# Own columns laid out by the host and modulated step by step, in a decoder layer on eight cores

**Trace summary.** The page is one execution under the profiler, slowest core; times in us unless marked ns, Lnnn a source line. Parts: engine busy times, 40 slices in busy tenths (PEclk is TensorE's granted clock), DMA queues, the critical chain, the costliest instruction groups (busy, mean ns, idle before and its releaser), DMA issues.

```text
span 541.1 us, 6480 instructions; the slowest of 8 cores (534.2 to 541.1 us)
## 1 busy us (share of the span) xinstructions
PE 480.6 (89%) x2312; PEld 378.8 (70%) x2312; DVE 430.1 (79%) x620; ACT 271.0 (50%) x365; POOL 113.3 (21%) x56
## 2 busy tenths in 40 slices
PE   4737778999999948997999999999999999999993
PEld 1536567787777737785888876777888998678661
DVE  3879946978889995777798989869988897776494
ACT  3843323242333724555666365555646556755473
POOL 0036626967787700000000000000000000000001
PEclk9978879999999979998999999999989999999998
DMA  8999949979999789999999899988877989966841
GB/s 221 330 307 308 306 141 329 314 268 332 324 324 305 254 223 307 326 326 296 284 326 318 275 313 321 286 278 289 278 249 260 337 266 323 341 236 217 254 161 40
DMA packets 46842, 151.44 MB, mean 280 GB/s; under 512 B 5472, under 2 KB 6512, under 8 KB 46103
## 3 DMA queue, kind: packets, MB, share of 16 engines
q1 hardware_dynamic: 46745, 151.00, 86.4%
q0 software_dynamic: 32, 0.01, 0.0%
q10 hardware_dynamic: 32, 0.01, 0.0%
HBM read 150.46 MB, written 0.55 MB: 279 GB/s over the span
## 4 chain that ended last, share of the span: by engine, by line
PE 57%; DMA 16%; DVE 12%; POOL 6%; ACT 4%; issue 3%; SPq 1%; DVEq 0%; ACTq 0%
DMA w_raw<-stream 11%; PE bank L567 11%; PE bank L569 10%; PE bank L568 10%; PE bank L573 6%; PE bank L574 6%; DMA xo<-x_own 5%; DVE w_lo L1085 4%; POOL w_lo L1433 4%; DVE w_raw L1139 3%; ACT w_hi L903 2%; PE bank L623 2%; PE bank L626 2%; PE bank L629 2%; POOL h_lo L1438 2%
## 5 line engine op out<-in xcount | busy, mean ns | idle before, releaser
L903 ACT ACTIVATE w_hi<-w_raw 128x1024 fp32r<-128x1024 f32 (+7 forms) x209 | 187.1, 921 | 178.6 <-DMA w_raw<-stream 108.7
L1085 DVE TENSOR_TENSOR w_lo<-w_raw,w_hi 128x1024 fp32r<-128x1024 f32 (+3 forms) x176 | 184.7, 1077 | 40.0 <-ACT w_hi L903 39.1
L1433 POOL TENSOR_TENSOR w_lo<-w_raw,w_hi 128x896 fp32r<-128x896 f32 (+7 forms) x33 | 78.1, 2372 | 62.2 <-ACT w_hi L903 62.2
L567 PE MATMUL bank<-w_hi,h_hi 128*128 128x512 f32 (+1 forms) x192 | 71.4, 372 | 9.7 <-DVE w_lo L1085 9.6
L1448 POOL TENSOR_TENSOR fin<-fin,x_again 64x512 f32<-64x512 f32 x1 | 1.7, 1726 | 344.7 <-ACT fin L1070 344.7
L569 PE MATMUL bank<-w_hi,h_lo 128*128 128x512 f32 (+1 forms) x192 | 69.2, 360 | 0.0
L568 PE MATMUL bank<-w_lo,h_hi 128*128 128x512 f32 (+1 forms) x192 | 69.1, 360 | 0.0
L573 PE MATMUL bank<-w_hi,own 128*128 128x512 f32 (+2 forms) x144 | 56.4, 398 | 3.3 <-DVE w_lo L1085 3.3
L567 PE MATMUL bank<-h_hi,w_hi 128*128 128x512 f32 x112 | 45.5, 406 | 13.4 <-ACT xo_T L942 6.6
L574 PE MATMUL bank<-w_lo,own 128*128 128x512 f32 (+2 forms) x144 | 53.3, 377 | 0.0
L1139 DVE CUSTOM_DVE_ANT_0 w_raw<-w_raw,c_bc,b 128x1024 f32<-128x1024 f32 x16 | 31.1, 1941 | 22.8 <-DMA w_raw<-stream 22.8
(11 more groups left out here) (215 smaller groups left out, 791.1 us busy)
## 6 DMA issues: line engine op xcount, KB each, us to landing
w_raw<-stream SPq DMA_DIRECT2D x225, 512.0 KB, 7.6
w_raw<-stream SPq DMA_DIRECT2D x34, 256.0 KB, 6.9
w_raw<-stream SPq DMA_DIRECT2D x17, 448.0 KB, 6.1
x_sb<-x SPq DMA_DIRECT2D x4, 1024.0 KB, 12.1
w_raw<-stream SPq DMA_DIRECT2D x9, 320.0 KB, 6.5
w_raw<-stream SPq DMA_DIRECT2D x8, 274.0 KB, 5.5
w_raw<-stream SPq DMA_DIRECT2D x8, 262.0 KB, 6.0
bias_t<-t_rows SPq DMA_DIRECT2D x6, 128.0 KB, 6.5
```

Source lines behind the costliest of these rows:

```text
L567: pe.matmul(dst, a_hi, b_hi, start=first, stop=False)
L903: act.activation(split(w)[0], raw(w), ACT.Copy).then_inc(hi_done, 1)
L1085: dve.tensor_tensor(lo, raw(w), hi.bitcast(F32), ALU.subtract).then_inc(lo_done, 1)
L1433: pool.tensor_tensor(lo, raw(w), hi.bitcast(F32), ALU.subtract).then_inc(pool_lo, 1)
```

**Timings so far.**

| what | before |
|---|---|
| time, median of 3 runs | 545.06 us (540.57 to 546.34) |
| profiled execution | 542.88 us; its span, from first to last instruction of the slowest core, 541.1 us |
| spans of the eight cores | 534.2 to 541.1 us, mean granted clock 0.961 to 0.973 |
| busy | PE 480.6 us (89%), DVE 430.1 (79%), ACT 271.0 (50%), POOL 113.3 (21%) |
| DMA | 151.44 MB, mean 280 GB/s |
| one ada unit on DVE (L1139) | 1.95 us |
| modulation of the own columns (L1196, L1197) | 3.07 + 2.23 us, at 175.7 and 178.8 us |
| first x load issued | 2.48 us; the four small loads ahead of it from 0.75 us |

**Task.**

```python
mod = silu(c) @ w_ada[l] + b_ada[l]
shift, scale, gate = jnp.split(mod, 3, axis=-1)
h = _rms_norm(x, pre_norm[l]) * (1.0 + scale[:, None]) + shift[:, None]
proj = h @ w_in[l]           # 2048 columns in, then split in 18 parts
y_a = _short_conv(...)       # gated convolution, 3 taps
y_f = _forgetting_attention(...)
y_n = _native_sparse_attention(...)
y = jnp.concatenate([y_a * silu(z_a), y_f * silu(z_f), y_n * silu(z_n)], -1) @ w_out[l]
x = x + gate[:, None] * _rms_norm(y, post_norm[l])
```

**Patch.** The host lays out the 66 own tokens as columns (own_cols), and they are loaded behind step 2's units, once x is turned, instead of as rows behind step 0's. ScalarE squares them in step 2, TensorE sums the squares over partitions and all 16 tiles by matmuls with a matrix of ones, ScalarE takes the root in step 3, VectorE inverts it and norms the columns in step 5, and from step 6 on ScalarE modulates up to three tiles a step, one into own3's high part and one in full, as each step's scale and shift exist. The first early piece waits for the root instead of the copies. No early pieces stand in steps 13 and 14; the last two pieces of tiles 0 and 1 become one each, behind the last step, so the tail has pieces of 7, 6, 4 and 3 blocks instead of 4, 3, 2 and 1. The gate units are placed 0, 4, 22 and 6 (tail, compression part, third part, output part) instead of 6, 6, 16 and 4. The loads of x are issued first on SyncE's queue, the four small ones from ScalarE's. The total of the loads and of the matmuls on weights stays.

```diff
-         (13, 0, 9, 14), (14, 1, 10, 15), (15, 2, 11, 16),
-         (KT, 3, 12, 16), (KT, 4, 13, 16), (KT, 0, 14, 16), (KT, 1, 15, 16)]
+         (15, 2, 11, 16), (KT, 0, 9, 16), (KT, 1, 10, 16), (KT, 3, 12, 16), (KT, 4, 13, 16)]
 NE = len(EARLY)
 N_TAIL = sum(step == KT for step, _, _, _ in EARLY)
 FLUSH_AT = 1
-OWN_ROUNDS = [(0, 7), (7, 14), (14, 16)]
-GATES_TAIL, GATES_A, GATES_B = 6, 12, 28
+OWN_AFTER = 3 * (ADA_PER + 1) - 1
+OWN_SQUARE, OWN_SUM, OWN_STD, OWN_NORM = 2, 2, 3, 5
+def own_mixed_by(k):
+    return max(0, min(k + 1, 3 * (k - OWN_NORM)))
+GATES_TAIL, GATES_A, GATES_B = 0, 4, 26
...
-            sp.dma_start(cols[:, :], columns).then_inc(cols_in, 16)
-            sp.dma_start(cst[:, :], consts).then_inc(const_in, 16)
-            sp.dma_start(hot[:, :], onehot).then_inc(misc_in, 16)
-            sp.dma_start(rel[0:BUCKETS, :], rel_bias).then_inc(misc_in, 16)
...
-                if u == ADA_PER:
-                    sp.dma_start(xo[:, :], x_own).then_inc(x_in[ST], 16)
+                if u == OWN_AFTER:
+                    sp.wait_ge(xT_mm, 4 * ST)
+                    sp.dma_start(xo_T[:, :, :].rearrange("p k n -> p (k n)"), own_cols).then_inc(x_in[ST], 16)
...
-            def own_round(r):
-                if r == 0:
-                    pe.wait_ge(own_normed, 1)
-                else:
-                    pe.wait_ge(xo_act, r)
-                k0, k1 = OWN_ROUNDS[r]
-                for k in range(k0, k1):
-                    mm = pe.transpose(bank[7][:, (k - k0) * HALO:(k - k0 + 1) * HALO], xo[:, k * P:(k + 1) * P],
-                                      ident[0:HALO, 0:HALO])
+            def own_sums():
+                pe.wait_ge(x_sq, ST + 1)
+                for k in range(KT):
+                    mm = pe.matmul(bank[7][:, 0:HALO], ones, xo_mix[:, k, :], start=k == 0, stop=k == KT - 1)
                 mm.then_inc(xo_mm, 1)
...
                 if n == 7:
                     if e == 0:
-                        pe.wait_ge(xo_act, len(OWN_ROUNDS))
+                        pe.wait_ge(x_std, ST + 1)
...
-                if 1 <= k <= len(OWN_ROUNDS):
-                    own_round(k - 1)
+                if k == OWN_SUM:
+                    own_sums()
...
-                src, dst, n = (xo[:, :], sq_own[:, :], HALO) if s == ST else (
-                    x_sb[:, s, :], x_squares[:, s % 3, :], P)
-                act.activation(dst, src, ACT.Square, accum_out=stat[0:n, s:s + 1]).then_inc(x_sq, 1)
+                if s == ST:
+                    act.activation(xo_mix[:, :, :], xo_T[:, :, :], ACT.Square).then_inc(x_sq, 1)
+                else:
+                    act.activation(x_squares[:, s % 3, :], x_sb[:, s, :], ACT.Square,
+                                   accum_out=stat[:, s:s + 1]).then_inc(x_sq, 1)
+            act.dma_start(cols[:, :], columns).then_inc(cols_in, 16)
+            act.dma_start(cst[:, :], consts).then_inc(const_in, 16)
+            act.dma_start(hot[:, :], onehot).then_inc(misc_in, 16)
+            act.dma_start(rel[0:BUCKETS, :], rel_bias).then_inc(misc_in, 16)
...
-            def own_round(r):
-                k0, k1 = OWN_ROUNDS[r]
-                act.wait_ge(xo_mm, r + 1)
-                act.activation(xo_T[:, k0:k1, :].rearrange("p k n -> p (k n)"), bank[7][:, 0:(k1 - k0) * HALO],
-                               ACT.Copy).then_inc(xo_act, 1)
+            def own_std():
+                act.wait_ge(xo_mm, 1)
+                act.activation(own_rstd[:, 0, :], bank[7][:, 0:HALO], ACT.Sqrt, scale=1.0 / D,
+                               bias=eps_c[:, :]).then_inc(x_std, 1)
+            def own_mix(k):
+                by = {"scale": mod_sc[:, k:k + 1], "bias": mod_sh[:, k:k + 1]}
+                act.activation(own3[:, k, :, 0], xo_T[:, k, :], ACT.Identity, **by)
+                act.activation(xo_mix[:, k, :], xo_T[:, k, :], ACT.Identity, **by).then_inc(own_hi, 1)
             for k in range(KT):
                 hi_half(STEP_W[k][0])
-                if k == 0:
-                    square(ST)
-                    std(ST)
                 act.wait_ge(ada_used, ADA_PER * (k + 1))
                 act.activation(h_hi[:, k, :], xT[:, k, :], ACT.Identity, scale=mod_sc[:, k:k + 1],
                                bias=mod_sh[:, k:k + 1]).then_inc(h_rounded, 1)
@@ -955,15 +962,19 @@
                     act.wait_ge(h_ready, k - 1)
                 act.activation(x_mix[:, k % 2, :], xT[:, k, :], ACT.Identity, scale=mod_sc[:, k:k + 1],
                                bias=mod_sh[:, k:k + 1]).then_inc(h_full, 1)
+                if k == OWN_SQUARE:
+                    square(ST)
+                elif k == OWN_STD:
+                    own_std()
+                elif k == OWN_NORM + 1:
+                    act.wait_ge(own_normed, 1)
                 for w in STEP_W[k][1:]:
                     hi_half(w)
-                if 2 <= k < 2 + len(OWN_ROUNDS):
-                    own_round(k - 2)
-            for w in TAIL_W[:1]:
+                for i in range(own_mixed_by(k - 1), own_mixed_by(k)):
+                    own_mix(i)
+            for w in TAIL_W[:2]:
                 hi_half(w)
-            act.wait_ge(own_mixed, 1)
-            act.activation(own3[:, :, :, 0], xo_mix[:, :, :], ACT.Copy).then_inc(own_hi, 1)
             act.wait_ge(unit_used, FIRST_AT[-1] + 1)
             act.wait_ge(t5_out, 16)
@@ -971,7 +982,7 @@
                 act.activation(dst, bank[m][:, :], ACT.Copy).then_inc(kv_act, 1)
             for m in range(4):
                 act.activation(*by_slot(m, 0), ACT.Copy).then_inc(kv_act, 1)
-            for w in TAIL_W[1:]:
+            for w in TAIL_W[2:]:
...
-                    if k == 1 and q == 0:
-                        own = rstd[0:HALO, ST:ST + 1]
+                    if k == OWN_NORM and q == 0:
                         dve.wait_ge(x_std, ST + 1)
-                        fence(dve.reciprocal(own, own))
-                        dve.tensor_scalar(xo[:, :], xo[:, :], own, None, ALU.mult).then_inc(own_normed, 1)
+                        fence(dve.reciprocal(own_rstd[:, :, :], own_rstd[:, :, :]))
+                        dve.tensor_tensor(xo_T[:, :, :], xo_T[:, :, :], own_rstd[:, :, :].to_broadcast([P, KT, HALO]),
+                                          ALU.mult).then_inc(own_normed, 1)
...
-            dve.wait_ge(ada_used, ADA_PER * KT)
-            dve.wait_ge(xo_act, len(OWN_ROUNDS))
-            by_k = [t[:, :].rearrange("p (k n) -> p k n", n=1).to_broadcast([P, KT, HALO]) for t in (mod_sc, mod_sh)]
-            fence(dve.tensor_tensor(xo_mix[:, :, :], xo_T[:, :, :], by_k[0], ALU.mult))
-            dve.tensor_tensor(xo_mix[:, :, :], xo_mix[:, :, :], by_k[1], ALU.add).then_inc(own_mixed, 1)
             early_sums(KT - 2)
-            dve.wait_ge(own_mixed, 1)
-            dve.wait_ge(own_hi, 1)
+            dve.wait_ge(own_hi, KT)
             dve.tensor_tensor(own3[:, :, :, 1], xo_mix[:, :, :], own3[:, :, :, 0].bitcast(F32),
                               ALU.subtract).then_inc(own_lo, 1)
             dve.wait_ge(unit_used, FIRST_AT[-1] + 1)
@@ -1210,9 +1215,9 @@
             for n, e in enumerate(range(NE - N_TAIL, NE)):
                 ada_before(WEIGHTS[EARLY_AT[e]])
                 early_sum(e)
-            for n in range(AHEAD):
-                ada_before(WEIGHTS[N_FIRST + n])
-                lo_half(N_FIRST + n)
+                if n < AHEAD:
+                    ada_before(WEIGHTS[N_FIRST + n])
+                    lo_half(N_FIRST + n)
...
+        own_cols = np.ascontiguousarray(x_own.T.reshape(KT, P, HALO).transpose(1, 0, 2)).reshape(P, KT * HALO)
```

More of the change, by code:

```diff
@@ L332, with layer_program @@
     RAW_AT.append(16 + (RAW_AT[_u - NRAW] if _u >= NRAW else 0))
-def layer_program(nc, x, x_own, columns, b_forget, w2_k, w2_v, rel_bias, stream, consts, causal_in, onehot, out):
+def layer_program(nc, x, x_own, own_cols, columns, b_forget, w2_k, w2_v, rel_bias, stream, consts, causal_in, onehot, out):
     ctx = ExitStack()
@@ L372, in layer_program @@
         (own3,), o_late = row([("own3", [P, KT, HALO, 2], F32R)], o)
-        xo = at("xo", [HALO, D], F32, o)
         (kf, cum_T, head_rows, causal), o2 = row(
@@ L380, in layer_program @@
         (x_sb,), o_x = row([("x_sb", [P, ST, D], F32)], o)
-        (xo_T, xo_mix, x_mix), o_own = row([("xo_T", [P, KT, HALO], F32), ("xo_mix", [P, KT, HALO], F32),
-                                            ("x_mix", [P, 2, S], F32)], o)
+        (xo_T, xo_mix, x_mix, own_rstd), o_own = row(
+            [("xo_T", [P, KT, HALO], F32), ("xo_mix", [P, KT, HALO], F32), ("x_mix", [P, 2, S], F32),
+             ("own_rstd", [P, 1, HALO], F32)], o)
         assert o_own <= o_x
@@ L402, in layer_program @@
         w2 = at("w2", [P, 2, 2, HD], F32, end_of["qf_apart"] - 4 * HF * P)
-        sq_own = at("sq_own", [HALO, D], F32, end_of["kf_early"] - 4 * KF_EARLY * S)
         hot = at("hot", [BUCKETS + 1, DIST], F32, end_of["staged"] - 4 * 2 * S)
@@ L411, in layer_program @@
```

(13 more changed lines are left out.)

**After the run.** Slower: a run takes 1.9% more time than it did.

The changed kernel took 552.19 us (median of 5, 551.18 to 555.29) against 540.65 us (540.48 to 546.34) for the kernel before: a ratio of 1.0192 with an interval of 1.0124 to 1.026. It was slower by 1.9%; 531 us, 523 to 540, had been forecast. On another occasion the same changed kernel took 540.94 us, a ratio of 0.9957 (0.9921 to 0.9993) to the kernel before beside it; where no core was at the low clock, the middle times of the two were 540.74 and 540.77 us. So without that clock the change is worth nothing or less than one per cent, and the question is where a forecast gain of 14 us went.

The account below looks back on a forecast made before the run. TensorE was taken to set the end behind the first stage, the DMA stream ahead of it. From 545 us, 10 us came off the first stage and 5 us behind it, 1 us was added: 531 us, range 523 to 540.

Parts of the forecast that it names:

- forecast gain of 14 us: Whole kernel: 545 us less 10 us in the first stage and 5 us behind it, plus 1 us, giving 531 us.
- The issue order: Start of the kernel: x issued 1.7 us sooner, counted within the 3 us gain at the first h_hi.
- a gain of 3 us at the first h_hi: First stage: wait of up to 8.4 us shrinks as the own rows' square leaves step 0 and x comes sooner.
- The own columns: First stage: first early piece's 6.6 us wait for ScalarE's copies becomes one small square root; 5 us back.
- The tail: 180 to 200 us: TensorE idle 7.6 us, mostly waiting for w_lo; less VectorE work and longer pieces give 5 us.
- priced at 1 us: Third part: six more gate units, 12 us of VectorE work, and 32 small ScalarE operations cost 1 us together.
- the 2 us for the blocks moved behind the last step: First stage: ten 64 KB blocks, 0.65 MB, move behind the last step, saving 2 us of stream.
- The rival in which VectorE passes all 12 us of these gates on to TensorE: Third part: gates return as w_lo waits, own-column wait as one for their norm; 547 us; within 1% had 0.11.
- The sum: Whole kernel: 545 - 10 - 5 + 1 = 531 us.

Follow-up runs that it names:

- the first four experiments: Small loads put back ahead of x in the changed kernel (ratio 0.9796); kernel before with x first (1.0078), gates and pieces alone (539.60 us), own columns alone (533.74 us).

**Why the prediction was wrong.**

**In short.** Two things separate the measured 552.19 us from the forecast 531 us. Issuing x ahead of the small loads took back 8 us of what the rest of the change gains, so that at the full clock the changed kernel is level with the kernel before (540.74 against 540.77 us). And in all five executions of the result some cores were at a low clock, which puts their end about 12 us later.

**The issue order is the step that failed.** Issuing x first, 1.7 us sooner, was counted as part of a gain of 3 us at the first h_hi. It costs 8 us: with only the four small loads (0.55 MB) put back ahead of x, the changed kernel took 532.85 us (middle of three, all cores at the full clock) instead of 540.74 us (middle of nine, on another chip where the kernel before has the same core spans), and its ratio to the kernel before was 0.9796 (0.9768 to 0.9824). The step looked at when x is issued and not at what the start waits for. The ada units wait for c_bc; c_bc waits for the constants in cst and, since TensorE and VectorE have the work on two small tables (hot and rel) in front of it, for rel, the last of the small loads. Beside 4.2 MB of x, cst landed after 12.2 us instead of 5.5, rel was there at 16.4 instead of 7.1 us, and the first ada unit began at 32.97 instead of 24.98 us, the first matmul of the stage at 38.95 instead of 35.49. With the small loads first it began at 30.44 us. x won next to nothing: each of its loads was issued 1.7 us sooner and took 13.5 us to land instead of 12.1. The small loads are not late because ScalarE's queue is slow: with x held back until they had landed, cst took 5.1 us from that queue, and the kernel took 536.4 us. This is what the Trainium skill says in "DMA: Bandwidth & Descriptors", section "Issuing engines are not separate DMA queues": loads issued by different engines run on the same 16 DMA engines and interleave. The trace agrees, 12.2 against 5.5 us.

**Why the measured time was even higher than before.** In all five executions behind 552.19 us, two to six cores had a mean clock of 0.93. The trace of one shows 0.81 from 65 to 210 us on cores 0, 1 and 4 to 7 and 1.00 on cores 2 and 3, whose spans were 12 us shorter (534.6 and 536.0 against 544.4 to 548.8). The forecast had no term for that. The low clock is not made by the change alone: on another chip nine of ten executions of the same kernel were free of it, at 540.74 us, while 18 of 25 executions of the kernel before, beside the experiments, had such cores. What decides it was not found, and whether the change made it likelier on the occasion of the result is open, since of the five executions of the kernel before there (540.48 to 546.34 us) the clocks are not on record. So 1.0192 measures this clock together with the change; at the full clock the change measures as nothing.

**The own columns: right, and the main gain.** The wait of 6.6 us for the copies of the core's own turned tokens and the square ahead of the first h_hi were to be given back, 8 us with the earlier x. With the own columns alone changed, the kernel took 533.74 us in its one execution with every core at the full clock, against 540.10 to 543.60 us for the kernel before; the median core gained 4 us, 530.45 against 534.40, and the slowest core more. The first matmul of the stage moved from 35.5 to about 30.5 us. The 6.6 us had been read from core 0, where that wait is the longest of the eight (3.0 to 6.6 us).

**The tail: the mechanism was right, the price was not.** TensorE's idle time of 7.6 us in 180 to 200 us went, 5 us of it were forecast as gain. But the six gate units moved to the third part were priced at 1 us, together with 32 small ScalarE operations. With only the gate units and early pieces placed anew, TensorE's busy time in 300 to 440 us fell from 138.9 to 134.7 us, with new waits for VectorE, so this placement costs about 4 us there; the kernel gained some 1 us on its median core, and 3.5 us in its one execution with every core at the full clock, and not 4 us and the 2 us for the blocks moved behind the last step. VectorE was busy for 18.76 of 20 us in a window of that part, and that line had been read and priced all the same at next to nothing. The rival in which VectorE passes all 12 us of these gates on to TensorE was right for about a third of them.

**The sum.** Without the issue order the change is worth 10 us, with the small loads first 532.85 us against 543.07 us beside it, and not the 14 us forecast. On the median core it is 6.4 us, 528.0 against 534.4. The own columns carry most of it. The 545 us that the sum began from was the median of three executions; the median of five was 540.65 us, so the same 14 us taken from that would have given 527 us.

**What to carry to other kernels.**

Before a large load is put ahead of small ones, follow what the first busy engine waits for: here 0.5 MB of constants stood at the head of the longest chain of the start, and 4 MB of x issued beside them doubled their time to landing. The smallest and last of them, 0.8 KB, set the delay, because the work on it stood in front in TensorE's program. In this kernel such loads had to go first in the same queue; a queue of their own beside the large load did not give them precedence. When work is moved to a stage where the bound engine never idles, price it by the busy share of the engine that takes it there: here 12 us of gates on a VectorE busy for 94% of a window cost some 4 us. And look at the clock of each core before a difference of 2% is explained.

**What the runs showed of the hardware.**

The same late start cost different times in two kernels, both with all cores at the full clock. In the kernel before, where the square of the own rows, which waits for a load of its own, held back the first matmul anyway, issuing x first cost 3.2 us (first matmul 4 us later); in the changed kernel, where nothing did, it cost 7.9 us (8 us later). Both times the end moved by nearly as much as the first matmul, although 500 us of work lay between.

The stretch at a granted clock of 0.81 does not belong to one part of the kernel. In the traced execution of the changed kernel it stands from 65 to 210 us, in that of the kernel with the own columns alone from between 205 and 210 to about 363 us. Both times it begins soon after a stretch with idle time of TensorE, when TensorE is busy nearly throughout, and lasts some 150 us. A core at the low clock ended later by 9 us in the kernel before beside the first four experiments (medians 543.5 against 534.4 us), by 13 us with the own columns alone (543.3 against 530.5), and by 15 us in the kernel before with x issued first (553.4 against 538.6); the difference between these was not explained.
